# Adaptive-norm weights in blocks of output channels, each with one row block of the GLU gate weights, in the first tile of a hybrid decoder layer

## The edit

The host lays the shift and scale columns of w_ada out in 8 blocks, one per 128 output channels, with all 1,024 input rows in each (1 MB, 8 KB per partition). With a block, the shift and scale of its 128 channels are complete: TensorE sums the shift with 8 matmuls straight into a column, VectorE sums the scale in 8 operations of 128x128, and ScalarE makes h of those channels. Each block is followed in the queue by 256 KB of gate weights (128 rows, 512 columns), and the first four gate jobs take each block of h as it comes. GLU weights come in 32 loads of 256 KB in place of 16 of 512 KB, each cast on its own. x of tile 0 is ahead of the blocks; x of tile 1 comes after the gate weights and ahead of the value weights, and its transposes are put between the first and the last four value jobs. ScalarE, not VectorE, scales x of tile 0. PSUM banks of the first jobs are assigned by hand. The w_sgu, b_sgu and gate parts of the set-up come one tile later, and so do the first GpSimd DMA casts: the casts of stage 1 fall from 6 to 4, those of stage 2 rise from 5 to 7.

```diff
-P1_CASTS = {1: 2, 2: 2, 3: 1, 4: 1}
-P2_CASTS = (0, 1, 3, 4, 5)
+P1_CASTS = {2: 1, 3: 1, 4: 1, 5: 1}
+P2_CASTS = (0, 1, 2, 3, 4, 5, 6)
...
-            o += [("gate", 0, j) for j in range(8)] + [("val", 0, j) for j in range(8)]
-            o += [("tr", 1, k) for k in range(8)]
+            o += [("gate", 0, j) for j in range(8)] + [("val", 0, j) for j in range(4)]
+            o += [("tr", 1, k) for k in range(8)] + [("val", 0, j) for j in range(4, 8)]
...
-    wada_d = dt_in("w_ada", [D, 3 * D])
+    wmod_d = dt_in("w_mod", [8, 128, 2048])
+    wada_d = dt_in("w_ada_gate", [D, D])
...
+            def shift_columns(b, kc):
                 on.wait_ge("ld_ada%d" % kc, 16)
-                for half in range(2):
-                    last = pe.matmul(rows[half][0:1, :], col(C_C, kc), ada_st[kc][:, half * 512:(half + 1) * 512],
-                                     start=(kc == 0), stop=(kc == 7))
+                for rb in range(8):
+                    pe.matmul(b[:, 0:2], ada_st[kc][:, rb, 0, :], cols[:, C_C * 8 + rb:C_C * 8 + rb + 2],
+                              start=(rb == 0), stop=(rb == 7))
+
+            def scale_columns(b, kc):
+                sl = slice(kc * 128, kc * 128 + 128)
+                on.wait_ge("dve_ada", 8 * kc + 8)
+                pe.matmul(b[:, 2:4], acc[0][:, sl], ones32[:, 0:2], start=True, stop=False)
+                pe.matmul(b[:, 2:4], acc[1][:, sl], ones32[:, 0:2], start=False,
+                          stop=True).then_inc(sem["pe_mod"], 1)
+
+            def weight_row(kind, half, kc, jobs):
+
+                name = 2 * half + (kind == "val")
+                on.wait_ge("pool_cast", 8 * (half if kind == "gate" else 2 + half) + kc + 1)
+                on.wait_ge(*h_ready(0, kc))
+                for j in range(4 * half, 4 * half + 4):
+                    if kc == 0:
+                        jobs[j] = take(kind, 0, j)
+                    last = pe.matmul(jobs[j][:, :], gluw[name][:, kc, (j % 4) * 128:(j % 4) * 128 + 128],
+                                     h_strip(0, kc), start=(kc == 0), stop=(kc == 7))
                     if kc == 7:
-                        last.then_inc(sem["pe_row"], 1)
-
-            for kc in range(6):
-                shift_row(kc)
-            for kc in range(6):
-                transposes(0, kc)
-            shift_row(6)
-            shift_row(7)
-            b = take("mod", 0, 0)
-            on.wait_ge("dve_init", 1)
-            on.wait_ge("dve_ada", 16)
-            for q in range(8):
-                pe.matmul(b[:, 16 + 2 * q:18 + 2 * q], acc[:, q * 128:(q + 1) * 128],
-                          ones32[:, 0:2], start=True, stop=True)
-            on.wait_ge("act_row", 2)
-            for q in range(8):
-                last = pe.matmul(b[:, 2 * q:2 * q + 2], srow[0:1, q * 128:(q + 1) * 128], ones32[0:1, 0:2],
-                                 start=True, stop=True)
-            last.then_inc(sem["pe_mod"], 1)
-            transposes(0, 6)
-            transposes(0, 7)
-
-            def first_tile(kind, cast0):
-
-                jobs = [None] * 8
-                for kc in range(8):
-                    on.wait_ge("pool_cast", cast0 + kc + 1)
-                    on.wait_ge(*h_ready(0, kc))
-                    for j in range(8):
-                        if kc == 0:
-                            jobs[j] = take(kind, 0, j)
-                        w = gluw[(0 if kind == "gate" else 1) + 2 * (j // 4)]
-                        last = pe.matmul(jobs[j][:, :], w[:, kc, (j % 4) * 128:(j % 4) * 128 + 128], h_strip(0, kc),
-                                         start=(kc == 0), stop=(kc == 7))
-                        if kc == 7:
-                            last.then_inc(sem["pe_" + kind], 1)
-
-            first_tile("gate", 0)
-            first_tile("val", 8)
+                        last.then_inc(sem["pe_" + kind], 1)
+
+            jobs = {}
+            transposes(0, 0)
+            for kc in range(8):
+                bcol = take("col", 0, kc)
+                shift_columns(bcol, kc)
+                if kc > 0:
+                    weight_row("gate", 0, kc - 1, jobs)
+                if kc + 1 < 8:
+                    transposes(0, kc + 1)
+                scale_columns(bcol, kc)
+            weight_row("gate", 0, 7, jobs)
+            for kc in range(8):
+                weight_row("gate", 1, kc, jobs)
+            for kc in range(8):
+                weight_row("val", 0, kc, jobs)
             for kc in range(8):
                 transposes(1, kc)
+            for kc in range(8):
+                weight_row("val", 1, kc, jobs)
...
-            for kc in (0, 2, 4, 6):
+            for u in range(4):
+                x_scale(0, u)
+            for kc in range(8):
                 h_out(0, kc)
...
             def ada(kc):
                 on.wait_ge("ld_ada%d" % kc, 16)
-                for blk in range(2):
-                    sl = slice(blk * 512, blk * 512 + 512)
-                    src = ada_st[kc][:, 1024 + blk * 512:1536 + blk * 512]
-                    if kc == 0:
-                        dve.tensor_scalar(out=acc[:, sl], in0=src, scalar1=col(C_C, 0), scalar2=None,
+                sl = slice(kc * 128, kc * 128 + 128)
+                for rb in range(8):
+                    src = ada_st[kc][:, rb, 1, :]
+                    if rb < 2:
+                        dve.tensor_scalar(out=acc[rb][:, sl], in0=src, scalar1=col(C_C, rb), scalar2=None,
                                           op0=ALU.mult).then_inc(sem["dve_ada"], 1)
                     else:
-                        on.wait_ge("dve_ada", 2 * kc + blk - 1)
-                        dve.scalar_tensor_tensor(out=acc[:, sl], in0=src, scalar=col(C_C, kc),
-                                                 in1=acc[:, sl], op0=ALU.mult,
+                        on.wait_ge("dve_ada", 8 * kc + rb - 1)
+                        dve.scalar_tensor_tensor(out=acc[rb % 2][:, sl], in0=src, scalar=col(C_C, rb),
+                                                 in1=acc[rb % 2][:, sl], op0=ALU.mult,
                                                  op1=ALU.add).then_inc(sem["dve_ada"], 1)
+
+            def modulation(kc):
+                bcol = bank("col", 0, kc)
+                on.wait_ge("pe_mod", kc + 1)
+                dve.tensor_tensor(out=shift_col[:, kc:kc + 1], in0=bcol[:, 0:1], in1=col(C_BSH, kc),
+                                  op=ALU.add).then_inc(sem["dve_mod"], 1)
+                dve.scalar_tensor_tensor(out=a_col[:, kc:kc + 1], in0=bcol[:, 2:3],
+                                         scalar=bsc1[:, kc:kc + 1], in1=col(C_GPRE, kc), op0=ALU.add,
+                                         op1=ALU.mult).then_inc(sem["dve_mod"], 1)
...
                 xprep_a(0, u)
-                ada(u)
-                xprep_b(0, u)
-            for kc in range(4, 8):
+            on.wait_ge("dve_init", 4)
+            for kc in range(8):
                 ada(kc)
-            on.wait_ge("pe_mod", 1)
-            bmod = bank("mod", 0, 0)
-            dve.tensor_tensor(out=shift_col[:, :], in0=bmod[:, 0:16:2], in1=cols[:, C_BSH * 8:C_BSH * 8 + 8],
-                              op=ALU.add).then_inc(sem["dve_mod"], 1)
-            dve.tensor_tensor(out=a_col[:, :], in0=bmod[:, 16:32:2], in1=cols[:, C_BSC * 8:C_BSC * 8 + 8],
-                              op=ALU.add).then_inc(sem["dve_stat"], 1)
-            n_stat[0] += 1
-            on.wait_ge("dve_stat", n_stat[0])
-            dve.scalar_tensor_tensor(out=a_col[:, :], in0=a_col[:, :], scalar=1.0,
-                                     in1=cols[:, C_GPRE * 8:C_GPRE * 8 + 8], op0=ALU.add,
-                                     op1=ALU.mult).then_inc(sem["dve_mod"], 1)
-            on.wait_ge("dve_mod", 2)
-            for kc in (1, 3, 5, 7):
-                on.wait_ge("pe_tr", kc + 1)
-                dve.tensor_scalar(out=h_strip_by_phase(0, kc), in0=phases(bank("tr", 0, kc)[:, :]),
-                                  scalar1=a_col[:, kc:kc + 1], scalar2=shift_col[:, kc:kc + 1], op0=ALU.mult,
-                                  op1=ALU.add).then_inc(sem["dve_hT"], 1)
+                modulation(kc)
...
+            def cast_row(n):
+                on.wait_ge("ld_gw%d" % (n % 16), 16 * (n // 16 + 1))
+                pool.tensor_copy(out=gluw[(0, 2, 1, 3)[n // 8]][:, n % 8, :], in_=glu_f[n % 16][:, :]
+                                 ).then_inc(sem["pool_cast"], 1)
 
             for n in range(16):
-                cast_rows(n)
+                cast_row(n)
             for u in range(4):
+                cast_row(16 + 2 * u)
+                cast_row(17 + 2 * u)
+                on.wait_ge("act_xn", u + 1)
                 rstd(u, 5)
+            for n in range(24, 32):
+                cast_row(n)
...
+            def load_ada(kc):
+                sp.dma_start(out=ada_st[kc].ap().rearrange("q a b c -> q (a b c)"), in_=wmod_d[kc]
+                             ).then_inc(sem["ld_ada%d" % kc], 16)
+
+            def load_row(n):
+
```

(118 more changed lines are left out.)

15 lines of the change are left out of this document (removed).

## What the kernel has to compute

```python
# x (8, 4096, 1024), c (8, 1024), w_ada (1024, 3072), w_in (1024, 8192), all float32
mod = c @ w_ada + b_ada
shift, scale, gate = split(mod, 3)
h = rmsnorm(x, g_pre) * (1 + scale) + shift
p = h @ w_in                       # [GLU value | GLU gate | z_a | u | v | z_b | gate A | gate B]
a = val * sigmoid(glu)             # then causal depthwise conv, width 31, layernorm, silu, * silu(z_a), @ w_conv_out
# branch B: gelu(u) * (tril(w_s) layernorm(gelu(v)) + b) * silu(z_b), @ w_sgu_out
merged = sigmoid(gA) * y_a + sigmoid(gB) * y_b
x = x + gate * (merged @ w_o)      # final rmsnorm follows
```

## Baseline

| | us |
|---|---|
| time, median of 3 runs (1384.92 to 1620.19) | 1387.01 |
| profiled execution, own time | 1392.22 |
| its span (slowest of 8 cores; 1383.2 to 1390.7) | 1390.7 |
| TensorE busy | 1347.4 (97%) |
| VectorE busy | 759.3 (55%) |
| ScalarE busy | 594.8 (43%) |
| GpSimd busy | 355.0 (26%) |
| DMA queue of SyncE | 51.6% of 16 engines' span, 234.09 MB |

### Profiler output for the unedited kernel

The page is one execution under the profiler, slowest core; times in us unless marked ns, Lnnn a source line. Parts: engine busy times, 40 slices in busy tenths (PEclk is TensorE's granted clock), DMA queues, the critical chain, the costliest instruction groups (busy, mean ns, idle before and its releaser), DMA issues.

```text
span 1390.7 us, 21307 instructions; the slowest of 8 cores (1383.2 to 1390.7 us)
## 1 busy us (share of the span) xinstructions
PE 1347.4 (97%) x6630; PEld 645.1 (46%) x6630; DVE 759.3 (55%) x1284; ACT 594.8 (43%) x926; POOL 355.0 (26%) x320
## 2 busy tenths in 40 slices
PE   4999999999999989999999999999999999999997
PEld 0445555545565534444444444444444444444443
DVE  5166744424555565377268357537638627736734
ACT  0244444427677744336135225324423513613533
POOL 0412300007676233033033013104203303303301
PEclk9899999999999999999999999999999999999999
DMA  9989999636879779466468367457457637645733
GB/s 277 319 263 191 202 169 203 160 102 130 166 137 150 187 199 195 155 234 215 174 191 263 127 221 258 152 186 234 160 178 238 217 125 239 214 179 200 255 124 150
DMA packets 109950, 269.01 MB, mean 193 GB/s; under 512 B 6288, under 2 KB 74256, under 8 KB 92432
## 3 DMA queue, kind: packets, MB, share of 16 engines
q1 hardware_dynamic: 67856, 234.09, 51.6%
q0 software_dynamic: 16640, 16.78, 12.0%
q10 hardware_dynamic: 25344, 16.78, 3.9%
HBM read 248.75 MB, written 50.33 MB: 215 GB/s over the span
## 4 chain that ended last, share of the span: by engine, by line
PE 86%; DMA 6%; SPq 3%; DVE 3%; issue 2%; ACT 0%; POOL 0%; DVEq 0%; ACTq 0%; POOLq 0%
PE ps L334 51%; PE ps L342 8%; PE ps L505 7%; PE ps L367 7%; PE ps L463 6%; DMA sb_R<-scr_a 3%; PE ps L473 2%; DMA sb_xn<-x 2%; PE ps L326 2%; SPq L1338 2%; DMA sb_wb<-scr_w 1%; SPq L1340 1%; PE ps L356 1%; DVE sb_S L931 1%; DVE sb_small L750 0%
## 5 line engine op out<-in xcount | busy, mean ns | idle before, releaser
L334 PE MATMUL ps<-sb_hT,sb_wb 128*128 128x512 bf16 x2560 | 579.4, 380 | 2.7 <-DMA sb_wb<-scr_w 2.4
L334 PEld LDWEIGHTS ps<-sb_hT,sb_wb 128*128 128x128 bf16 x2560 | 250.8, 98 | 307.1 <-issue 9.4
L334 PE MATMUL ps<-sb_hT,sb_glu_all 128*128 128x512 bf16 x896 | 198.4, 379 | 0.9 <-ACT sb_hT L526 0.9
L1201 POOL TENSOR_TENSOR sb_S<-sb_S,sb_sq 128x512 f32<-128x512 f32 x56 | 81.5, 1455 | 461.5 <-ACT sb_sq L632 458.4
L334 PEld LDWEIGHTS ps<-sb_hT,sb_glu_all 128*128 128x128 bf16 x896 | 87.6, 98 | 102.1 <-issue 2.8
L1213 POOL TENSOR_TENSOR sb_t32a<-sb_ys,sb_meanB 128x512 f32<-128x512 bf16 x64 | 83.6, 1315 | 187.5 <-DVE sb_meanB L970 99.2
L505 PE MATMUL ps<-sb_s,sb_wb 128*128 128x512 bf16 x512 | 121.5, 379 | 5.0 <-DVE sb_s L921 5.0
L1112 POOL TENSOR_TENSOR sb_small<-sb_small 128x1 f32<-128x1 f32 x92 | 56.9, 618 | 268.9 <-DVE sb_small L759 183.6
L463 PE MATMUL ps<-sb_wb,sb_hT 128*128 128x512 bf16 x512 | 122.0, 382 | 0.0
L1061 DVE TENSOR_TENSOR sb_mbt<-ps,sb_sg 128x512 bf16<-128x512 f32 x64 | 44.3, 692 | 142.3 <-PE ps L342 139.6
L342 PE MATMUL ps<-sb_ys,sb_wb 128*128 128x512 bf16 x512 | 120.9, 379 | 0.0
(11 more groups left out here) (112 smaller groups left out, 1452.8 us busy)
## 6 DMA issues: line engine op xcount, KB each, us to landing
sb_wb<-scr_w SPq DMA_DIRECT2D x128, 1024.0 KB, 7.3
sb_xn<-x SPq DMA_DIRECT2D x32, 512.0 KB, 21.4
sb_xf<-x SPq DMA_DIRECT2D x32, 512.0 KB, 11.2
out<-sb_xf SPq DMA_DIRECT2D x30, 512.0 KB, 3.9
scr_w<-w_in POOLq DMA_DIRECT2D x10, 1024.0 KB, 33.8
sb_ada<-w_ada SPq DMA_DIRECT2D x8, 1024.0 KB, 21.2
scr_a<-sb_aTs ACTq DMA_DIRECT2D x16, 512.0 KB, 15.5
sb_R<-scr_a SPq DMA_DIRECT2D x32, 256.0 KB, 7.4
```

The lines of the kernel that those rows point to most:

```text
L334: last = pe.matmul(b[:, :], w[:, kc, (n % 4) * 128:(n % 4) * 128 + 128], h_strip(i, kc), start=(kc == 0), stop=(kc == 7))
L1201: pool.tensor_tensor(out=S2[:, :], in0=S2[:, :], in1=sq[j % 2][:, :], op=ALU.add).then_inc(sem["pool_s2"], 1)
```

## Measured

Slower: a run takes 1.6% more time than it did.

The changed kernel takes 1410.28 us (median), the kernel before 1389.67 us in the same comparison: ratio 1.0162, 95% interval 1.0142 to 1.0181, slower, though by less than 2%. The forecast was 1378 us.

What follows compares the result with a forecast made beforehand. TensorE sets the end once tile 1 starts: last block near 45 us, h done at 50, then 24.5 us of matmuls and 3.7 of transposes to 78 us, 9 us sooner than before; predicted 1378 us, from 1370 to 1387.

Steps and rivals of the forecast that it cites:

- The end follows the start of tile 1.: Whole span: TensorE is almost never idle after tile 1 starts at 87.3 us, so moving that start sets the gain.
- The data: last block near 45 us, 4.1 us a block.: Tile 0 loads: 12.6 MB at about 320 GB/s take 39 us, plus some 6 us for start and tail.
- VectorE needs at most 2.7 us a block.: Block loop of tile 0: VectorE's 8 scale operations at 0.34 us each fit in the 4.1 us a block takes to arrive.
- TensorE needs 1.9 us for the shift, 1.0 for four gate matmuls and 1.0 for the transposes and scale column, "so both just keep up": Block loop of tile 0: TensorE's work on a block, like VectorE's, keeps up with data arriving every 4.1 us.
- Then 100 matmuls and the transposes, 28.2 us.: Tile 0 after h at 50 us: 100 of 128 matmuls take 24.5 us and transposes 3.7, ending at 78 us.
- Two casts more in stage 2 may cost a microsecond or so.: Stage 2: two added casts cost perhaps a microsecond, while total loads and later work stay as they are.
- The adverse case: Strongest way to the other side: slower VectorE-TensorE hand-over, low clock through the tile, casts delaying convolution loads; 1391 us together.

## Looking back

### Why the prediction was wrong

The main cause of the measured outcome: the new loop over blocks of w_ada is run by TensorE at the lower clock level, 1.2 GHz, and takes 6.64 us a block where the data come every 4.1 us, so tile 1 starts at 95 to 101 us instead of 87 to 91. On a core on which the same loop came to the full level early it took 3.45 us a block, and tile 1 started at 83.3 us. With seven of the eight two-column shift matmuls of a block left out, tile 1 started at 81 to 83 us and the ratio to before fell from 1.0162 to 1.0048 (17 us). A second cause is separate: the cast that the change put last in stage 2 makes TensorE wait 8 to 9 us for the first weights of stage 3 on half of the cores. With that one cast moved forward the ratio was 1.0099 (9 us less). With both edits one execution took 1384.95 us, 25 us less.

Point by point:

- *The end follows the start of tile 1.* Only in part. Tile 1 started 13.1 us later on the slowest core and the span is 19.0 us longer, but part of the rest is a new wait of 8.8 us far behind tile 0. And on core 1, without that wait, a start 13.2 us later left 2.4 us at the end, since its stages 2 and 3 were 9 us shorter than before. Why the stretch from the start of stage 3 to the end takes 908 us on some cores and 919 on others, in either kernel, was not traced.
- *The data: last block near 45 us, 4.1 us a block.* Right. Once seven of eight shift matmuls were left out, TensorE waited for blocks until 38.8 and 42.9 us, 4.1 us apart, and took up the last one at 46 us.
- *VectorE needs at most 2.7 us a block.* It held nearly: its eight operations took 2.8 us (304 and 360 ns each). On core 3 the changed loop never waits for them, and with one shift matmul a block it waits 1.8 to 3.0 us in all.
- *TensorE needs 1.9 us for the shift, 1.0 for four gate matmuls and 1.0 for the transposes and scale column, "so both just keep up".* This is the step that failed. Measured: 3.41 + 1.66 + 0.86 + 0.71 = 6.64 us. The shift is 1.8 times its price, the other two 1.6 times. The counts were right; the prices were rows of the old kernel taken while TensorE ran at the full level. Sixteen two-column instructions of the old kernel (L401, on core 1) took 1.9 us right behind fp32 matmuls of 512 columns that ran at 0.45 us each, the full pace:

```profile
38.74 3.59 PE L386 MATMUL ps<-sb_ada,sb_cols 128*1 128x512 f32 x8
42.52 1.92 PE L401 MATMUL ps<-sb_ones,sb_acc 128*128 128x2 f32 x16 [0.18 <-issue]
```

In the new loop the level stayed low from the first transposes at 18.6 us to some matmuls after 71.5 us. On a core that happened to turn to the full level early, the same round took 3.45 us, under the 4.1 of its data: with that pace the step would have been right.
- *Then 100 matmuls and the transposes, 28.2 us.* From 71.5 to 100.4 it was 28.8 us. Right, though part of it again was slow pace: with filler matmuls ahead, which left the level high, the same stretch took 26.5 us.
- *Two casts more in stage 2 may cost a microsecond or so.* This missed too, by about 8 us, and it rested on no row. What mattered was not how many casts there are but where the last one stands: at 466.6 us where it was at 440.6 before (slowest core of each kernel), 9 us ahead of a load that TensorE waits for.
- *The adverse case (5.5 us a block, a low clock in tile 0, casts that delay loads: 1391 us).* It named the kinds of both mechanisms, but sized the loop at 5.5 and not 6.64 us, put its length down to the hand-over between VectorE and TensorE and not to TensorE's own pace, and looked for the delay at the convolution and not at the weights behind it.

The Trainium skill, "TensorE: Matmul & The Clock Gate", section "What's actually happening", says that the half rate is the default and that activity releases it. The trace agrees with the first part: the first matmuls, at 18.6 us, are at 1.2 GHz. With the second it agrees only in part: TensorE's records have no gap from 18.6 to 70 us on core 3, and the rate stayed at half throughout. The Trainium skill, in the section "Wait — 56ns, not 53.3ns?" of the same page, gives 426.7 and 215.7 ns from start to start for 512 columns at the two levels; measured here were 415 and 217 ns, near to both, and the sums above use the measured ones.

What stays open: which feature of the work keeps the level low. With eight wide matmuls of zero weights added to a block the level rose after one or two such rounds on each of the eight cores and stayed up, and tile 1 started at 87.4 to 92.4 us, but neither the number nor the order of the added matmuls was varied. And a full repair, with all shift terms kept and the last cast early, was not built.

### What to carry to other kernels

Price a TensorE step by a row taken at the clock level at which the new step will run, and look for the level in the start-to-start time of a known shape, not in the busy share: here busy was full while the engine ran at half pace. A loop with many narrow fp32 matmuls in front of the dense work can stay at the lower level for its whole length, as here for 50 us. When background transfers are moved, look at what is loaded while each is in flight at its new place: here one transfer of 1 MB took up to 22 us, and put 9 us ahead of an awaited load it made TensorE wait 9 us. And compare more than the slowest core: it can be another core after the change, with other waits.

### What the runs showed of the hardware

**The granted clock can read 1.00 while the pace is half.** A window of the changed kernel on core 3 (length, then PE, PEld, DVE, ACT, POOL busy, PEclk, DMA share, GB/s):

```profile
60.00:70.00 10.00, 10.00 (x41) 8.04 (x41) 2.34 (x11) 0.78 (x1) 1.23 (x2) 1.00 1.03 327
```

All of it is at 415 ns for 512 columns. The kernel before shows the same at its start, in TensorE's timeline on core 1:

```profile
11.84 3.57 PE L386 MATMUL ps<-sb_ada,sb_cols 128*1 128x512 f32 x4 [11.84 <-DMA sb_ada<-w_ada]
...
22.09 1.88 PE L386 MATMUL ps<-sb_ada,sb_cols 128*1 128x512 f32 x4 [1.90 <-DMA sb_ada<-w_ada]
```

The same four instructions take 3.57 and then 1.88 us, and the window from 10 to 20 us, all slow, has PEclk 1.00. In the windows read here the column is 1.00 until the level falls for the first time after a full stretch. On core 6 of the changed kernel, where the level had risen and fallen once, a slow round of the same length as those before reads 0.50 (same columns):

```profile
24.00:50.00 26.00, 26.00 (x112) 21.90 (x111) 9.34 (x40) 3.11 (x4) 6.03 (x10) 1.00 1.00 328
55.00:60.00 5.00, 5.00 (x22) 3.98 (x22) 2.60 (x10) 0.78 (x1) 1.37 (x2) 0.50 0.95 247
```

In both stretches the shift's sixteen instructions take 3.55 us. So the slow pace is the lower level, and the 1.00 ahead of the first change is not to be trusted. The 0.75 that the kernel before shows between 50 and 60 us told of a clock that had already been up, and a plain 1.00 at the start tells nothing. The Trainium skill, "TensorE: Matmul & The Clock Gate", section "Seeing it yourself", warns that the recorded clock events are unreliable on trn2; these rows agree with that caution.

**In this loop the level also fell again.** On core 6 of the changed kernel the shift's sixteen instructions took 1.93 us at 51.0 us and 3.55 us in the next round, at 54.9 us, with no idle time between. With the cast schedule of before, core 1 ran at the full level from 31.1 us on and fell back at about 51 us (four gate matmuls took 1.49 us where they had taken 1.02), after a single wait of 0.8 us in between.

**Cores of one execution differ in when the level rises.** With the changed kernel and the cast schedule of before, tile 1 started at 83.3 us on core 1 and at 100.3 on core 2 of one execution. With only the last cast moved it started at 83.7 on core 4 and at 101.2 on core 2. The slowest core sets the time, so it pays when any core stays low.

**Loads beside a cast from GpSimd's queue took twice as long.** On core 3 of the changed kernel the first four weight loads of stage 3 took 14.8 us (median) from issue to landing, with a cast issued 9 us ahead of them that took 21.9 us. On core 1 the cast landed after 10.3 us, 1 us into the loads, and these took 7.5 us. The Trainium skill, "DMA: Bandwidth & Descriptors", section "Queues, rings and completion order", says that each DMA engine takes its queues in turn; that agrees with these times. Why the cast takes 10 us on some cores and 22 on others no run here shows.
